# Five octets by seven products in the second FF2 half, three of them from stored weight sums

### What is the reference?

```python
h = _rmsnorm(x, ln1_w[l])
proj = jnp.einsum("bsd,de->bse", h, w_in[l])              # 2048 -> QKV, gate and other columns
...                                                       # two attention branches, merged, added to x
h = _rmsnorm(x, ln2_w[l])
u = jax.nn.relu(jnp.einsum("bsd,df->bsf", h, w_ff1[l]))   # FF1: 2048 -> 8192
x = x + jnp.einsum("bsf,fd->bsd", jnp.square(u), w_ff2[l])  # FF2: 8192 -> 2048
```

### What does the change do?

In the second FF2 half five octets of a pass, not three, go by seven products: 0, 2, 3, 5 and 6. For octets 2 and 5 VectorE makes the weight sums during the pass as before, into the room of the transposed x (`st`), which nothing reads by then. For octets 0, 3 and 6 of both passes the sums are made early, in 12 blocks: while the QKV columns run, SyncE loads a block of the FF2 weight into one of two buffers (`early`), VectorE does three subtractions on it at set steps (`SUM_STEPS`; a step is a piece of the QKV groups), and SyncE stores it in a DRAM tensor (`w_sums`), from which the pass later loads it like a weight. The first half keeps octets 0, 3 and 5. The buffers of `u` move, and some semaphores are merged.

```diff
-SEVENS = (0, 3, 5)
-OCTET_PIECES = [len(PRODUCTS) if o in SEVENS else 4 for o in range(OCTETS)]
-HALF_PIECES = 2 * sum(OCTET_PIECES)
-MORE_PIECES = HALF_PIECES - 64
+LOCAL = ((0, 3, 5), (2, 5))
+STORED = ((), (0, 3, 6))
+SEVENS = tuple(tuple(sorted(LOCAL[half] + STORED[half])) for half in range(2))
+OCTET_PIECES = [[len(PRODUCTS) if o in sevens else 4 for o in range(OCTETS)] for sevens in SEVENS]
+HALF_PIECES = [2 * sum(pieces) for pieces in OCTET_PIECES]
+MORE_PIECES = HALF_PIECES[0] - 64
+
+STORED_OCTETS = [(half, np_, o) for half in range(2) for np_ in range(2) for o in STORED[half]]
+SUM_STEPS = [17, 25, 33, 41, 49, 54, 59, 64, 69, 74, 79, 86]
+STORED_SUMS = 3 * len(SUM_STEPS)
 SUMS = 8
...
-        u_shape = [[P, 7, 2, P] if o in SEVENS else [P, 4, TT * P] for o in range(OCTETS)]
-        u_hi = [sb(f"u_hi{o}", u_shape[o], F32R, at) for o, at in enumerate((100, 128, 132, 107, 136, 114, 140, 160))]
-        u_lo = [sb(f"u_lo{o}", u_shape[o], F32R, at) for o, at in enumerate((121, 164, 168, 172, 179, 183, 190, 194))]
-        us = [sb("us_even", [P, 4, TT * P], F32, 198), sb("us_odd", [P, 4, TT * P], F32, 202)]
-        sum2 = sb("sum2", [P, N], F32, 198)
-        sum3 = sb("sum3", [P, N], F32, 200)
+        us = [sb("us_even", [P, 4, TT * P], F32, 160), sb("us_odd", [P, 4, TT * P], F32, 164)]
+        sum2 = sb("sum2", [P, N], F32, 160)
+        sum3 = sb("sum3", [P, N], F32, 162)
         u_sums = sb("u_sums", [P, 4, 2, P], F32, 210)
-        t_sums = [sb(f"t_sums{n}", [P, 2, N], F32, 206 + 4 * n) for n in range(4)]
+        t_sums = [[sb(f"t_sums{half}_{n}", [P, 2, N], F32, at + 4 * n) for n in range(4)]
+                  for half, at in enumerate((206, 64))]
+
+        def place_u(half):
+
+            wide = [100, 107, 114, 121] + ([168 + 7 * n for n in range(6)] if half else [180, 187])
+            narrow = [128, 132, 136, 140] + ([214, 218] if half else [168, 172, 176, 194, 198, 202])
+
+            def one(name, o):
+                seven = o in SEVENS[half]
+                return sb(f"{name}{half}_{o}", [P, 7, 2, P] if seven else [P, 4, TT * P], F32R,
+                          (wide if seven else narrow).pop(0))
+            return [one("u_hi", o) for o in range(OCTETS)], [one("u_lo", o) for o in range(OCTETS)]
+        u_hi, u_lo = zip(*(place_u(half) for half in range(2)))
+
+        early = [sb(f"early_sum{n}", [P, 2, 2 * N], F32, 100 + 8 * n) for n in range(2)]
+        w_sums = nc.dram_tensor("w_sums", (len(STORED_OCTETS), P, 4, 2, N), F32).ap()
...
         def sums_before(half, np_, o):
-            return 4 * (len(SEVENS) * (2 * half + np_) + SEVENS.index(o))
+            before = 2 * len(LOCAL[0]) * half + len(LOCAL[half]) * np_ + LOCAL[half].index(o)
+            return STORED_SUMS + 4 * before
 
         def source(half, np_, o, n):
 
-            t = tile0(half, np_, o)
-            if o in SEVENS and n >= 3:
-                return t_sums[n - 3][:], ev["t_made"], sums_before(half, np_, o) + n - 2
-            which, k = ((0, 0), (0, 2), (1, 2))[n] if o in SEVENS else (n // 2, 2 * (n % 2))
-            return raw[:, (t + which) % RAW, k:k + 2, :], landed[(t + which) % RAW], 16 * ((t + which) // RAW) + 16
+            if o in LOCAL[half] and n >= 3:
+                return t_sums[half][n - 3][:], ev["t_made"], sums_before(half, np_, o) + n - 2
+            if o in STORED[half]:
+                which, k = ((0, 0), (0, 2), (1, 0), (2, 0), (3, 2), (2, 2), (3, 0))[n]
+            else:
+                which, k = ((0, 0), (0, 2), (1, 2))[n] if o in LOCAL[half] else (n // 2, 2 * (n % 2))
+            t = tile_at(half, np_, o, which)
+            return raw[:, t % RAW, k:k + 2, :], landed[t % RAW], 16 * (t // RAW) + 16
+
+        def sums_now(at, after):
+
+            return [h for h, step in enumerate(SUM_STEPS) if step + after == at]
...
-            def product_tile(half, np_, o, which, first=False):
-
-                t = tile0(half, np_, o) + which
-                if first:
+            def product_tile(half, i, np_, o, which):
+
+                t = tile_at(half, np_, o, which)
+                if i < RAW:
                     sp.wait_ge(lo_ready, 2 * t - 6 + MORE_PIECES * half)
                 else:
-                    octet_used(half, *divmod(OCTETS * np_ + o - 2, OCTETS), which)
-                sp.dma_start(raw[:, t % RAW], w_2_v[:, 32 * half + 4 * o:32 * half + 4 * o + 4,
-                                                    span(N * (2 * np_ + which), N)]).then_inc(landed[t % RAW], 16)
+                    octet_used(half, *tiles_of(half)[i - RAW])
+                dst, k = raw[:, t % RAW], 32 * half + 4 * o
+                if o in STORED[half] and which >= 2:
+                    src = w_sums[STORED_OCTETS.index((half, np_, o)), :, 2 * which - 4:2 * which - 2]
+                    dst = dst.rearrange("p (q k) n -> p q k n", k=2)
+                elif o in STORED[half] and which:
+                    dst, src = dst[:, 0:2], w_2_v[:, k + 2:k + 4, span(N * (2 * np_ + 1), N)]
+                else:
+                    src = w_2_v[:, k:k + 4, span(N * (2 * np_ + which), N)]
+                sp.dma_start(dst, src).then_inc(landed[t % RAW], 16)
 
             def octet_used(half, np_, o, which):
 
-                a = piece0(half) + octet0(np_, o)
-                if o in SEVENS:
+                a = piece0(half) + octet0(half, np_, o)
+                if o in STORED[half]:
+                    sp.wait_ge(lo_ready, a + (2, 3, 6, 7)[which])
+                elif o in LOCAL[half]:
                     sp.wait_ge(lo_ready, a + 2 + which)
                     sp.wait_ge(ev["t_made"], sums_before(half, np_, o) + 4 - which)
                 else:
                     sp.wait_ge(lo_ready, a + 2 * which + 2)
+
+            def sums_in(h):
+
+                half, np_, o = STORED_OCTETS[h // 2]
+                if h >= 2:
+                    sp.wait_ge(ev[f"t_out{h % 2}"], 16 * (h // 2))
+                else:
+                    sp.wait_ge(ev["x_square"], TT)
+                    sp.wait_ge(ev["x_split_lo"], KC)
+                k = 32 * half + 4 * o + h % 2
+                src = w_2_v[:, k:k + 3:2, span(2 * N * np_, 2 * N)]
+                sp.dma_start(early[h % 2][:], src).then_inc(ev[f"t_in{h % 2}"], 16)
+
+            def sums_out(h):
+                sp.wait_ge(ev["t_made"], 3 * h + 3)
+                sp.dma_start(w_sums[h // 2, :, :, h % 2, :], early[h % 2][:].rearrange("p r (c n) -> p (r c) n", c=2))\
+                    .then_inc(ev[f"t_out{h % 2}"], 16)
+
+            def quad_and_sums(q, w, k, c):
+                for j in range(4):
+                    tile(q, j, w, k + 4 * j, c)
+                    for at in (8 * (q - 1) + 2 * j - 4, 8 * (q - 1) + 2 * j - 3):
+                        for h in sums_now(at, 2):
+                            sums_out(h)
+                        for h in sums_now(at, -5):
+                            sums_in(h)
...
-            with sp.Fori(1, 3) as i:
-                quad(2 * i, w_in_v, 0, COL_SWA + N * i)
-                quad(2 * i + 1, w_in_v, 0, COL_SWA + SW + N * i)
-            with sp.Fori(0, 3) as i:
-                quad(QA + 6 + i, w_in_v, 0, COL_SWA + 2 * SW + N * i)
-            with sp.Fori(0, 8) as i:
+            for i in range(1, 3):
+                quad_and_sums(2 * i, w_in_v, 0, COL_SWA + N * i)
+                quad_and_sums(2 * i + 1, w_in_v, 0, COL_SWA + SW + N * i)
+            for i in range(3):
+                quad_and_sums(QA + 6 + i, w_in_v, 0, COL_SWA + 2 * SW + N * i)
+            for i in range(4):
+                quad_and_sums(QB + i, w_in_v, 0, COL_GDN + N * i)
+            with sp.Fori(4, 8) as i:
...
+                    sp.wait_ge(ev["t_out0"], 8 * len(SUM_STEPS))
+                    sp.wait_ge(ev["t_out1"], 8 * len(SUM_STEPS))
                 with sp.Fori(half, 8) as i:
                     quad(qf + i, w_1_v, 0, FF // 2 * half + N * i, more=MORE_PIECES * half)
-                for np_ in range(2):
-                    for o in range(OCTETS):
-                        for which in range(2):
-                            product_tile(half, np_, o, which, first=np_ == 0 and o < 2)
+                for i, (np_, o, which) in enumerate(tiles_of(half)):
+                    product_tile(half, i, np_, o, which)
...
+            def stored_sums(at):
+
+                for h in sums_now(at, 0):
+                    b = early[h % 2]
+                    lower, upper = b[:, 1], b[:, 0].rearrange("p (c n) -> p c n", c=2)
+                    dve.wait_ge(ev[f"t_in{h % 2}"], 16 * (h // 2) + 16)
+                    dve.tensor_tensor(upper, b[:, :, N:2 * N], upper, ALU.subtract).then_inc(ev["t_made"], 1)
+                    dve.wait_ge(ev["t_made"], 3 * h + 1)
+                    dve.tensor_tensor(lower[:, N:2 * N], lower[:, N:2 * N], b[:, 0, 0:N], ALU.subtract)\
+                        .then_inc(ev["t_made"], 1)
+                for h in sums_now(at, 1):
+                    lower = early[h % 2][:, 1]
```

(152 more changed lines are left out.)

39 lines of the change are left out of this document (19 added, 20 removed).

### What does the profiler show before the change?

The page is one execution under the profiler, slowest core; times in us unless marked ns, Lnnn a source line. Parts: engine busy times, 40 slices in busy tenths (PEclk is TensorE's granted clock), DMA queues, the critical chain, the costliest instruction groups (busy, mean ns, idle before and its releaser), DMA issues.

```text
span 1513.7 us, 19520 instructions
## 1 busy us (share of the span) xinstructions
PE 1503.6 (99%) x7508; PEld 1268.1 (84%) x7508; DVE 1074.2 (71%) x1274; ACT 783.6 (52%) x884; POOL 85.1 (6%) x121
## 2 busy tenths in 40 slices
PE   9999999999999999999999999999999999999999
PEld 6888888888888888888888888888888888888887
DVE  6866645778776877876655556688887566688976
ACT  6555444676654444544344545455544445455543
POOL 5000000000040100100000101100000101100000
PEclk9999999999999999999999999999999999999999
DMA  8565554454544444445655666656666665656662
GB/s 289 183 207 183 184 190 154 153 164 161 174 142 166 140 139 160 141 143 176 241 194 169 196 192 194 189 190 204 204 197 208 187 184 189 193 193 211 208 213 92
DMA packets 140295, 276.13 MB, mean 182 GB/s; under 512 B 7105, under 2 KB 7617, under 8 KB 139969
## 3 DMA queue, kind: packets, MB, share of 16 engines
q1 hardware_dynamic: 138960, 273.05, 55.0%
q10 hardware_dynamic: 1264, 2.13, 0.4%
HBM read 273.06 MB, written 2.10 MB: 182 GB/s over the span
## 4 chain that ended last, share of the span: by engine, by line
PE 95%; DVE 3%; issue 1%; ACT 0%; DMA 0%; SPq 0%; DVEq 0%; ACTq 0%
PE banks L493 43%; PE banks L852 16%; PE banks L920 14%; PE banks L855 8%; PE banks L898 8%; PE banks L509 2%; DVE lo L1404 1%; PE banks L758 1%; PE banks L633 1%; PE banks L606 1%; DVE diag L1423 1%; PE banks L749 1%; DMA x_tok<-in_x 0%; DVE both__111 L1423 0%; ACT hi L953 0%
## 5 line engine op out<-in xcount | busy, mean ns | idle before, releaser
L1404 DVE TENSOR_TENSOR lo<-raw,hi 128x1024 fp32r<-128x1024 f32 x384 | 472.6, 1235 | 317.3 <-ACT hi L953 313.9
L953 ACT ACTIVATE hi<-raw 128x1024 fp32r<-128x1024 f32 x383 | 404.7, 1058 | 439.6 <-PE banks L493 262.4
L493 PE MATMUL banks<-hi,st 128*128 128x512 f32 x1600 | 504.1, 396 | 2.2 <-DVE gates L1729 1.6
L493 PEld LDWEIGHTS banks<-hi,st 128*128 128x128 f32 x1600 | 292.5, 188 | 59.0 <-issue 2.3
L852 PE MATMUL banks<-st,hi 128*128 128x512 f32 x1024 | 321.6, 395 | 0.0
L493 PE MATMUL banks<-lo,st 128*128 128x512 f32 x800 | 312.2, 390 | 0.0
L855 PEld LDWEIGHTS banks<-st,lo 128*128 128x128 f32 x1024 | 192.4, 188 | 45.4
L855 PE MATMUL banks<-st,lo 128*128 128x256 f32 x1024 | 201.2, 278 | 0.0
L1354 ACT ACTIVATE hi<-raw 128x1024 fp32r<-128x1024 f32 x116 | 123.1, 1061 | 137.6 <-PE banks L920 115.3
L493 PEld LDWEIGHTS banks<-lo,st 128*128 128x128 f32 x800 | 150.2, 188 | 32.1
L1996 DVE TENSOR_TENSOR lo<-raw,hi 128x1024 fp32r<-128x1024 f32 x116 | 141.4, 1222 | 44.2 <-ACT hi L1354 41.7
(11 more groups left out here) (293 smaller groups left out, 1563.9 us busy)
## 6 DMA issues: line engine op xcount, KB each, us to landing
raw<-in_w_ff SPq DMA_DIRECT2D x128, 1024.0 KB, 5.2
raw<-in_w_in SPq DMA_DIRECT2D x99, 1024.0 KB, 5.0
raw<-in_w_out SPq DMA_DIRECT2D x16, 1024.0 KB, 5.3
raw<-in_w_gdn_proj SPq DMA_DIRECT2D x8, 1024.0 KB, 5.3
raw<-in_w_swa_proj SPq DMA_DIRECT2D x4, 1024.0 KB, 5.2
x_tok<-in_x SPq DMA_DIRECT2D x2, 1024.0 KB, 9.4
x<-in_x SPq DMA_DIRECT2D x1, 2048.0 KB, 7.7
raw<-in_w_in SPq DMA_DIRECT2D x2, 512.0 KB, 7.8
```

The costliest lines, as they stand in the source:

```text
L493: last = pe.matmul(acc[:, t], w[:, k0 + 2 * m + kk, P * t:P * t + P], v[:, (i + more) % PIECES, kk, :], start=m == 0 and kk == 0 and a == ...
L953: act.activation(hi[:, (i + more) % PIECES], raw[:, i // 2 % RAW, 2 * (i % 2):2 * (i % 2) + 2, :], ACT.Copy)\
L1404: dve.tensor_tensor(lo[:, (i + more) % PIECES], raw[:, i // 2 % RAW, 2 * (i % 2):2 * (i % 2) + 2, :], hi[:, (i + more) % PIECES].bitcast(F ...
```

### How long did it take before?

| what | value |
|---|---|
| time, median of 3 runs | 1515.36 us |
| profiled execution, its own time | 1515.4 us |
| span of the profiled execution | 1513.7 us |
| TensorE busy | 1503.6 us, 99% of the span |
| VectorE busy | 1074.2 us, 71% |
| ScalarE busy | 783.6 us, 52% |
| mean DMA rate over the span | 182 GB/s |
| chain that ended last | TensorE 95%, VectorE 3%, issue 1% |
| granted TensorE clock | full in all 40 slices |

### Did it help?

About level: a run takes 0.15% more time than it did.

The changed kernel takes 1517.93 us against 1515.96 us for the kernel before, medians of 20 runs each; the ratio is 1.0015 with a 95% interval of 1.0008 to 1.0021. It is slower by about 2 us.

What follows compares the result with a forecast made beforehand. TensorE, busy 99% of the span, was taken to bound the kernel before and after. 1515.4 - 5.4 (matmuls) + 5.2 (QKV waits) + 0.8 (second FF2 half waits) = 1516.0 us, range 1510.5 to 1521.0.

Steps and rivals of the forecast that it cites:

- a gain in the second FF2 half: Second FF2 half: four octets by seven products save six matmuls, 1.36 us each, 5.4 us in all.
- new waits in the QKV columns: QKV columns: subtractions before a split with 0.8 us spare make TensorE wait about 1.0 us, five times, 5.2 us.
- The term that was too small: Second FF2 half: VectorE's added work is tight but four pieces of lead should cover it; 0 to 1 us new waiting.
- The feared traffic: QKV columns: extra 24 MB through the DMA queue makes TensorE wait another 5 us, 1521 us; slower had chance 0.26.

### Why the prediction came out right, and which term was too small

The forecast was 1516.0 us, 0.6 us more than the 1515.4 us that it started from: a gain in the second FF2 half that new waits in the QKV columns give back. The kernel before takes 1515.96 us and the changed one 1517.93 us, 2.0 us more. Gain and price are over 5 us each and nearly cancel, so a time near the forecast says little by itself; that each is there in the size foretold is shown by the runs that measure them apart.

- **The main cause.** The gain is eaten by the place of five of the twelve early weight-sum blocks. Each puts a 1024-wide and a 512-wide VectorE subtraction (1.9 us) in front of the second split after a rope block, where VectorE has no lead left, and TensorE waits: a group of QKV columns lasts 23.81 instead of 22.68 us, 1.1 us five times, and the QKV stage grows by 5.5 us. With these five blocks one step later and the same work and traffic, the groups are at 22.68 us again and the kernel takes 1512.53 us. With the early loads, subtractions and stores alone and FF2 as it was before, it takes 1521.33 us, 5.4 us over the kernel before. The prediction had read this from the timeline before (0.8 us to spare, about 1.8 us put in) and set 5.2 us, though five times its 1.0 us is 5.0.

- **The gain.** Foretold: six matmuls fewer in each of four octets, 24 in all, 5.4 us at 1.36 us for six. Six still take 1.37 us, and with lighter tile loads the half falls from 165.7 to 160.5 us, by 5.2 us. So the saving was sized right. The Trainium skill, in TensorE: Matmul & The Clock Gate, Back-to-back issue gap, puts a stream of matmuls with 512 columns at about 131 ns each, and an isolated gap at 512/2.4 + 2.5 = 216 ns; by the first the 24 would be worth an estimated 3.1 us. This trace's float32 products disagree with it: 1.36/6 = 0.227 us, and the measurement decides.

- **The term that was too small.** The prediction put 0 to 1 us of new waiting in the second FF2 half, arguing from VectorE's work alone: some 75 us in a pass of 80, with four pieces of lead for the crowded octets. The half gained 3.7 us instead of 5.4, so 1.7 us were lost. VectorE is busy for 143.27 of 162.00 us there, 72 us a pass, no more than foretold, and behind the crowded end of a pass there is one wait of 0.3 us. What was left out is when the tiles land. An octet from stored sums takes 3.5 MB through four 1 MB slots where a plain one takes 2 MB, and the tiles for octets 2 and 5 are loaded two octets behind it, into the slots that it frees last. In the first pass those of octet 5 were issued at 1385.8 and 1387.1 us and took 7.6 and 9.0 us to land, while the usual time of such a load in this half was 5.2 us before the change; by that time the later one, an estimate, would have been there at 1392.3, before VectorE came to it at 1392.7. VectorE stands still up to 3.5 us for these tiles, then has four sums and four splits to do before TensorE's next need, and comes 0.3 to 0.8 us late at four places. With the tiles of octets 1 and 4 halved (their other rows left out) and the blocks one step later, at the same work, four of five such waits went, and the kernel took 1510.82 us where it took 1512.53 us with full tiles.

- **The feared traffic.** The other way to lose, 24 MB more through the DMA queue in the QKV columns, cost nothing that can be seen. From 170 to 250 us the engines move 328 GB/s instead of 173, at a DMA share of 0.93, and VectorE waits for an early block there, 0.9 us at most; but TensorE waits for none of it, and the kernel with the blocks one step later carries the same bytes with no wait of TensorE on a split in the QKV columns, in 225.4 us where the kernel before needs 225.9. The Trainium skill, in Perfetto Trace Analysis, Roofline, gives about 435 GB/s for the 16 DMA engines of one core. The trace before shows 402 GB/s over ten microseconds (737 to 747 us); over two microseconds counts reach 446 GB/s after the change (1408.1 to 1410.1 us), but they take each packet at its start, which blurs so short a stretch. So they agree as far as they go.

- **The sum as measured:** -5.4 for the matmuls, +5.5 in the QKV columns, +1.7 at the tiles, together +1.8 us; the medians differ by 1.97 us. The forecast is 1.9 us low: 0.6 us because it started from 1515.4 us instead of the median 1515.96, 0.3 in the QKV columns, 0.9 at the tiles (0.8 set, 1.7 measured); the rest, under 0.2 us, no row accounts for.

What stays open: the 0.9 us at the start, which is in the profiles of every changed kernel and not in the one profile before. The medians close without it, but that does not show its cause. Open too is which loads make the tiles for octets 2 and 5 land late: the run with halved tiles moved fewer bytes in the whole half.

### What carries over to other kernels?

Work put into the idle time of a helper engine is free only if it stands where that engine has lead over the engine that bounds the kernel. Average idle time (VectorE was busy for 82 of 115 us from 55 to 170 us before the change) does not tell that. The spare time of the next item behind the insertion does, and moving the insertion by one step in program order was worth 5.4 us. And when an octet is made cheaper for TensorE by reading more bytes for it, check when the tiles land, not only whether the engines have the time.

### What did the hardware show that was not expected?

- A wait that the profile puts down to a DMA may hide a second one that ends at nearly the same time (at octet 5 of the first pass ScalarE's `hi` was done at 1395.34 us and the tile there by 1396.18): after the sums moved behind the splits, 11.2 us of waiting for tiles became 16.7 us of waiting for `hi`, and the kernel got 1.2 us slower.
- TensorE's granted clock at the start. Windows 7 to 9 and 9 to 11 us, two lines before the change and two after (length, busy us and count of PE, PEld, DVE, ACT, POOL, then granted clock, DMA share, GB/s):

```profile
7.00:9.00 2.00, 0.24 (x2) 0.24 (x3) 1.02 (x2) 0.00 (x0) 0.63 (x2) 1.00 1.01 398
9.00:11.00 2.00, 2.00 (x18) 1.95 (x17) 0.17 (x1) 1.04 (x3) 1.86 (x6) 1.00 1.06 408
...
7.00:9.00 2.00, 0.55 (x5) 0.36 (x4) 1.02 (x2) 0.00 (x0) 0.50 (x1) 0.88 1.01 399
9.00:11.00 2.00, 2.00 (x11) 2.00 (x10) 0.00 (x0) 0.24 (x1) 1.72 (x7) 0.50 1.05 406
```

  After the change TensorE was busy for 0.55 of 2 us, waiting for x, and its clock fell to the 1.2 GHz level. In the kernel before it was busy for 0.24 us of the same stretch and the clock stayed at 2.4 GHz. What decides between the two these runs do not show.
